# Wide matmuls for the rotary heads and the memory's keys in a decoder-layer kernel

## The diff under test

The twenty rotary jobs and the four MK jobs become wide. ScalarE moves the upper half of the bank to SBUF (`rope_move`), VectorE adds the lower half and thereby frees the bank (`rope_sum`); then follow the second half split, the two half copies (now from SBUF, to another buffer) and the three rotation operations. A new semaphore counts the finished rotations. For MK, ScalarE moves the upper half ahead of the merges, and VectorE adds and scales.

```diff
-            def turn(off, job, n_out):
+            def rope_move(off, job, n_turn):
                 act.wait_ge(half_done, off(2) + (2 * job + 2))
-                act.wait_ge(taken, off(1) + (BANKS + n_out))
-                src = bank[job % 4]
-                nc.scalar.activation(spare[0:64, 0, :], src[64:P, 0:T], ACT.Copy)
-                nc.scalar.activation(spare[64:P, 0, :], src[0:64, 0:T], ACT.Copy).then_inc(turned, 1)
+                act.wait_ge(rotated, off(1) + (n_turn + 1))
+                nc.scalar.activation(unturned, bank[job % 4][:, T:2 * T], ACT.Copy).then_inc(rope_moved, 1)
+            def turn(off, n_out):
+                act.wait_ge(taken, off(1) + (BANKS + n_out + 1))
+                nc.scalar.activation(swapped[0:64, :], unturned[64:P, :], ACT.Copy)
+                nc.scalar.activation(swapped[64:P, :], unturned[0:64, :], ACT.Copy).then_inc(turned, 1)
...
                     split(by(i), JOB_C + s + 2, 0)
-                    turn(by(i), JOB_C + s, OUT_C + s)
+                    rope_move(by(i), JOB_C + s, s)
                     if s == 1:
...
                     split(by(i), JOB_C + s + 2, 1)
+                    turn(by(i), OUT_C + s)
...
                 split(none, JOB_MK + s + 2, 0)
+                act.wait_ge(half_done, 2 * (JOB_MK + s) + 2)
+                act.wait_ge(taken, BANKS + OUT_MK + s)
+                act.wait_ge(rotated, 1 + 2 * HEADS_C + 2 * HEADS_A)
+                nc.scalar.activation(swapped, bank[s][:, T:2 * T], ACT.Copy).then_inc(wide_moved, 1)
                 if s == 2:
                     norm_factor(N_C, MIX_C * P, extra[3], F_C)
                 merge_high(2 * s)
...
-            def roped(off, slot, n_turn, n_out, job):
+            def rope_sum(off, n_turn, job):
                 done(off, job)
-                src = bank[job % 4]
+                dve.wait_ge(rope_moved, off(1) + (n_turn + 1))
+                tt(unturned, unturned, bank[job % 4][:, 0:T], ALU.add).then_inc(taken, 1)
+            def roped(off, slot, n_turn):
                 dve.wait_ge(turned, off(1) + (n_turn + 1))
-                tt(spare[:, 1, :], src[:, 0:T], rope[:, 0, :], ALU.mult).then_inc(rope_made, 1)
-                tt(spare[:, 0, :], spare[:, 0, :], rope[:, 1, :], ALU.mult).then_inc(rope_made, 1)
+                tt(unturned, unturned, rope[:, 0, :], ALU.mult).then_inc(rope_made, 1)
+                tt(swapped, swapped, rope[:, 1, :], ALU.mult).then_inc(rope_made, 1)
                 dve.wait_ge(rope_made, off(2) + (2 * n_turn + 2))
-                tt(slot, spare[:, 0, :], spare[:, 1, :], ALU.add).then_inc(taken, 1)
+                tt(slot, swapped, unturned, ALU.add).then_inc(rotated, 1)
...
                     split(by(i), JOB_C + s + 2, 0)
-                    roped(by(i), qk[:, i * 4 + (SLOT_C + s), :], s, OUT_C + s, JOB_C + s)
+                    rope_sum(by(i), s, JOB_C + s)
                     split(by(i), JOB_C + s + 2, 1)
+                    roped(by(i), qk[:, i * 4 + (SLOT_C + s), :], s)
                     if s == 0:
...
                 done(none, job)
-                tt(qk[:, SLOT_MK + s, :], bank[s][:, 0:T], factor[:, F_MEM, 0:T], ALU.mult).then_inc(taken, 1)
+                dve.wait_ge(wide_moved, 2 * HEADS_B + s + 1)
+                tt(swapped, swapped, bank[s][:, 0:T], ALU.add).then_inc(wide_added, 1)
+                dve.wait_ge(wide_added, 2 * HEADS_B + s + 1)
+                tt(qk[:, SLOT_MK + s, :], swapped, factor[:, F_MEM, 0:T], ALU.mult).then_inc(taken, 1)
...
-                    job_of(by(i), JOB_C + s, OUT_C + s, part_a, wide=False)
+                    job_of(by(i), JOB_C + s, OUT_C + s, part_a)
...
-                job_of(none, JOB_MK + s, OUT_MK + s, part_b, wide=False)
+                job_of(none, JOB_MK + s, OUT_MK + s, part_b)
```

More of the change, by code:

```diff
@@ L125, in build @@
         spare, squares = quad[:, 0:2, :], quad[:, 2:4, :]
+        unturned, swapped = quad[:, 0, :], quad[:, 3, :]
         acc = sb("acc", [P, T])
@@ L202, in build @@
         rope_ready, v_scaled = sem("rope_ready"), sem("v_scaled")
-        turned, rope_made = sem("turned"), sem("rope_made")
+        rope_moved, turned, rope_made, rotated = sem("rope_moved"), sem("turned"), sem("rope_made"), sem("rotated")
         held_ready, s_ready, t_ready, o_ready, o_taken = (
@@ L601, in _ @@
                     split(by(i), JOB_A + s + 2, 0)
-                    turn(by(i), JOB_A + s, OUT_A + s)
+                    rope_move(by(i), JOB_A + s, 2 * HEADS_C + s)
                     if s == 1:
@@ L609, in _ @@
                     split(by(i), JOB_A + s + 2, 1)
+                    turn(by(i), OUT_A + s)
                 act.wait_ge(o_ready, i + 5)
@@ L944, in _ @@
             dve.sem_inc(taken, BANKS)
+            dve.sem_inc(rotated, 1)
             for t in range(KT):
@@ L1021, in _ @@
                             tt(score[h], score[h], extra[2 + h][:, 0:CAUSAL], ALU.subtract).then_inc(logw_ready, 1)
-            dve.wait_ge(taken, BANKS + OUT_A)
+            dve.wait_ge(rotated, 1 + 2 * HEADS_C)
             with dve.Fori(0, HEADS_A // 2) as i:
@@ L1031, in _ @@
                     split(by(i), JOB_A + s + 2, 0)
-                    roped(by(i), qk[:, i * 8 + slot_a(s), :], 2 * HEADS_C + s, OUT_A + s, JOB_A + s)
+                    rope_sum(by(i), 2 * HEADS_C + s, JOB_A + s)
                     split(by(i), JOB_A + s + 2, 1)
+                    roped(by(i), qk[:, i * 8 + slot_a(s), :], 2 * HEADS_C + s)
                     if s == 0:
@@ L1076, in group_a @@
                     nc.vector.reciprocal(total[:, 0:4], total[:, 0:4]).then_inc(inv_a, 1)
-            dve.wait_ge(taken, BANKS + OUT_MK)
+            dve.wait_ge(rotated, 1 + 2 * HEADS_C + 2 * HEADS_A)
             for s in range(4):
@@ L1161, in _ @@
                 if s < 4:
-                    added(none, JOB_CQ + s, 2 * HEADS_B + s, qk[:, SLOT_CQ + s, :], factor[:, F_X1, 0:T])
+                    added(none, JOB_CQ + s, 2 * HEADS_B + CROSS + s, qk[:, SLOT_CQ + s, :], factor[:, F_X1, 0:T])
                 if s == 7:
@@ L1537, in _ @@
                 for s in range(4):
-                    job_of(by(i), JOB_A + s, OUT_A + s, part_a, wide=False)
+                    job_of(by(i), JOB_A + s, OUT_A + s, part_a)
                     if s == 0:
@@ L1563, in group_a @@
                     pe.wait_ge(o_taken, 1 + HEADS_B + MIX_C + 2 * i)
+                    pe.wait_ge(rotated, 1 + 2 * HEADS_C + 4 * (i + 1))
                     for h in range(2):
```

## What the kernel has to compute

```python
def apply_rope(x, cos, sin):
    x1, x2 = jnp.split(x, 2, axis=-1)
    return jnp.concatenate([x1 * cos - x2 * sin, x2 * cos + x1 * sin], axis=-1)

qkv = einsum('bsd,de->bse', rms_norm(x, g_mix), w_in)          # 16 heads of 128: q, k, v
o_a = moba_attention(apply_rope(q[:, :4]), apply_rope(k[:, :4]), v[:, :4])        # heads A
o_b = stick_breaking_attention(q[:, 4:10], k[:, 4:10], v[:, 4:10])                # heads B, no rotation
o_c = dilated_mixture(apply_rope(q[:, 10:]), apply_rope(k[:, 10:]), v[:, 10:])    # heads C
x = x + concat(rms_norm(o_a), rms_norm(o_b), rms_norm(o_c)) @ w_out
x = x + cross_attention(rms_norm(x), rms_norm(mem), w_q, w_kv, w_o)
```

## Baseline

| what | value |
|---|---|
| time, median of 3 runs | 1193.54 us (1193.24 to 1193.71) |
| the profiled execution | 1193.42 us, span 1191.6 us |
| TensorE (PE) busy | 1177.9 us, 99% |
| VectorE (DVE) busy | 898.7 us, 75% |
| ScalarE (ACT) busy | 644.1 us, 54% |
| GpSimd (POOL) busy | 167.6 us, 14% |
| granted TensorE clock | 0.997 |

### Its profile

One profiled execution on the slowest core, in us unless ns is written; L12 is line 12 of the kernel. 1 busy time (PEld: TensorE's weight loads), 2 busy tenths in 40 slices (PEclk: granted clock), 3 DMA queues, 4 the chain that ended last, 5 costly groups with the idle time before them and its releaser, 6 DMA issues.

```text
span 1191.6 us, 17496 instructions
## 1 busy us (share of the span) xinstructions
PE 1177.9 (99%) x6284; PEld 1014.3 (85%) x6284; DVE 898.7 (75%) x1080; ACT 644.1 (54%) x830; POOL 167.6 (14%) x169
## 2 busy tenths in 40 slices
PE   9999999999999999999999999999999999999996
PEld 7888899999988989888888888888888888888885
DVE  6658766786667967768887878878788878687764
ACT  6445545555555756655644565645465554476453
POOL 2907500030322503300000000000000000000043
PEclk9999999999999999999999999999999999999998
DMA  9664543344544444537446545646735645645631
GB/s 359 256 249 177 209 177 141 142 158 158 215 174 177 169 181 145 179 139 247 156 164 246 205 150 212 212 141 212 251 120 199 249 160 188 247 157 186 237 127 71
DMA packets 79122, 224.72 MB, mean 189 GB/s; under 512 B 3793, under 2 KB 4177, under 8 KB 68561
## 3 DMA queue, kind: packets, MB, share of 16 engines
q1 hardware_dynamic: 78336, 220.22, 51.8%
q10 hardware_dynamic: 720, 3.59, 0.8%
HBM read 221.69 MB, written 2.10 MB: 188 GB/s over the span
## 4 chain that ended last, share of the span: by engine, by line
PE 96%; DVE 1%; ACT 1%; issue 1%; DMA 1%; POOL 0%; SPq 0%; DVEq 0%; ACTq 0%
PE extra L1661 14%; PE extra L1663 14%; PE extra L1662 14%; PE banks L1414 5%; PE banks L1416 5%; PE banks L1415 5%; PE banks L1412 5%; PE banks L1409 5%; PE banks L1410 5%; PE banks L1455 3%; PE banks L1457 3%; PE banks L1456 3%; PE banks L1681 2%; PE banks L1682 2%; PE banks L1683 2%; PE extra L1683 2%
## 5 line engine op out<-in xcount | busy, mean ns | idle before, releaser
L740 ACT ACTIVATE w_high<-staged 128x1024 fp32r<-128x1024 f32 x282 | 295.3, 1058 | 250.8 <-PE extra L1663 213.4
L1198 DVE TENSOR_TENSOR w_low<-staged,w_high 128x1024 fp32r<-128x1024 f32 x282 | 342.0, 1226 | 105.0 <-ACT w_high L740 103.4
L904 DVE TENSOR_TENSOR w_low<-staged,w_high 128x1024 fp32r<-128x1024 f32 x151 | 196.7, 1307 | 91.3 <-ACT w_high L478 87.3
L478 ACT ACTIVATE w_high<-staged 128x1024 fp32r<-128x1024 f32 x144 | 151.3, 1057 | 125.7 <-PE banks L1457 47.5
L1661 PE MATMUL extra<-w_high,part_a 128*128 128x512 f32 x400 | 156.8, 392 | 0.0
L1663 PE MATMUL extra<-w_high,part_a 128*128 128x512 f32 x400 | 155.8, 389 | 0.0
L1662 PE MATMUL extra<-w_low,part_a 128*128 128x512 f32 x400 | 155.7, 389 | 0.0
L1661 PE MATMUL extra<-w_high,part_b 128*128 128x512 f32 x336 | 132.0, 393 | 0.0
L1663 PE MATMUL extra<-w_high,part_b 128*128 128x512 f32 x336 | 130.9, 390 | 0.0
L1662 PE MATMUL extra<-w_low,part_b 128*128 128x512 f32 x336 | 130.8, 389 | 0.0
L1414 PE MATMUL banks<-part_a,w_high 128*128 128x256 f32 x384 | 110.1, 287 | 0.1
(11 more groups left out here) (254 smaller groups left out, 2286.3 us busy)
## 6 DMA issues: line engine op xcount, KB each, us to landing
staged<-in_wup SPq DMA_DIRECT2D x64, 1024.0 KB, 5.1
staged<-in_wdown SPq DMA_DIRECT2D x64, 1024.0 KB, 5.1
staged<-in_wqk SPq DMA_DIRECT2D x32, 1024.0 KB, 4.8
staged<-in_wv SPq DMA_DIRECT2D x12, 1024.0 KB, 5.0
staged<-in_wbc SPq DMA_DIRECT2D x8, 1024.0 KB, 5.3
staged<-in_wmk SPq DMA_DIRECT2D x4, 1024.0 KB, 4.7
staged<-in_woa SPq DMA_DIRECT2D x4, 1024.0 KB, 4.7
staged<-in_wcq SPq DMA_DIRECT2D x4, 1024.0 KB, 4.8
```

The lines of the kernel that those rows point to most:

```text
L478: nc.scalar.activation(w_high[:, job % 2, cols], staged[:, job % 4, cols], ACT.Copy).then_inc(high_ready, 1)
L740: nc.scalar.activation(half_4d(w_high, h), src, ACT.Copy).then_inc(high_ready, made)
L904: tt(w_low[:, job % 2, cols], staged[:, job % 4, cols], f32(w_high[:, job % 2, cols]), ALU.subtract).then_inc(low_ready, 1)
L1198: tt(half_4d(w_low, h), src, f32(half_4d(w_high, h)), ALU.subtract).then_inc(low_ready, made)
```

## A guess before measuring

TensorE was taken to bound the stretch: -4.4 us from wide jobs, +2.2 (A groups), +2.3 (C groups) and +2.8 (MK) of waits give +2.9, so 1196.3 us, between 1191.5 and 1199.0.

## Measured

| | before | after |
|---|---|---|
| median of 7 runs | 1193.49 us | 1197.41 us |
| profiled span | 1191.6 us | 1195.9 us |
| TensorE busy, matmuls | 1177.9 us, 6284 | 1175.3 us, 5900 |

The account below looks back on a forecast made before the run.

Parts of the forecast that it names:

- The sum: Whole kernel: 4.4 us of gain against waits of 2.2, 2.3 and 2.8 us, +2.9 us in all.
- The gain of a wide job: TensorE's jobs: a wide one takes 5.57 us, a narrow one 5.75; about 0.18 us from each of 24.
- The C groups: Behind the second job, the moved rotation uses up some 0.3 us of slack: TensorE waits 0.75 us in each of three.
- The A groups: No slack between VectorE's scaling and the transposes, so the moved rotation makes TensorE wait 1.1 us in each of two.
- The prediction's own working: Three rotation operations of about 0.45 us each, less some 0.4 from ScalarE: the result comes about 0.95 us later.
- The transposes behind the third job of the memory's keys: In MK, ScalarE waits for the third job before the norm's logarithm, which the transposes need: 1.0 us.
- The start of the output projection: Last merges start only after the fourth MK job, then two GpSimd subtractions of 1.07 us follow: 1.8 us.
- The strongest counter-argument: Unseen slack in the engines' queues absorbs the waits, the full 4.4 us remain: 1189.1 us; faster was given 0.11.

## Afterwards

### Why the prediction was right, and where its sizes were off

The main cause is the order of the new operations in the queues of VectorE and ScalarE. The wide matmuls save about 4.2 us of TensorE's time, but the operations that TensorE waits for come so much later that its waits grow from 0.6 to 7.2 us in the profile's list. They cost some 8 us more than before: a row of the list counts from the end of the last matmul ahead, while without a wait the next piece starts before that end, so what a wait costs is taken from start to start of the matmuls around it. With the rotation put behind the operations that TensorE waits for, the kernel took 1192.27 us instead of 1197.41; with ScalarE's move for the memory's keys put behind the norm's logarithm and the merges as well, 1189.50, against 1193.39 before on that chip. So the gain of the wide jobs is real, all added operations fit beside it, and the order alone takes it away.

- **The prediction said** 1196.3 us, slower than before, as a gain of 4.4 us by wide jobs and 7.3 us of new waits. Measured: 1197.41 us. Direction and main mechanism, operations put ahead of those that TensorE waits for, were right. The sum came out 1.0 us too low (+2.9 against +3.9), and it is as near as that partly by luck, because two of the waits were put too high, two too low, and one was missing.
- **The gain of a wide job** was put at 0.18 us. Without waits on either side a C group of four jobs takes 26.68 us wide and 27.41 narrow, 0.18 for each job; a single job of heads A gives 5.75 - 5.59 = 0.16. So 24 jobs give about 4.2 us; the predicted 4.4 is a little more than 24 times 0.18. The gain is small for a job that drops a third of its matmuls, because the columns stay the same. Two input tiles take 0.72 us as six matmuls of 256 columns, and 0.70 us as two of 512 and two of 256.
- **The C groups** were to wait 0.75 us each. A group takes 27.51 us in the changed kernel and 26.68 with the rotation behind: 0.83 lost. The row of waits says 0.6 for each.
- **The A groups** were to wait 1.1 us more each. The row says 1.2, 0.9 more than the 0.3 that was there before; by the period it is 0.95 (28.68 us after 28.43, though four wide jobs are 0.7 shorter). So TensorE already stood still a little in these groups, where the prediction saw no visible gap. That A had no slack was read from VectorE's scaling ending just ahead of TensorE's start, and it held: with the rotation moved behind the scaling an A group's period fell to 27.40, 1.0 below that of the kernel before. The prediction's own working gives 0.95 us for this delay, and 0.65 in the C groups; where the last 0.1 or so comes from it does not say.
- **The first A group's scores** were not priced at all. Copies that they need stand in VectorE's queue behind the last C job's rotation, and TensorE waits 0.23 us by the row, about 0.5 from start to start. The narrow kernel with nothing but the rotation moved has the same wait (0.7 us), the kernel before has none.
- **The transposes behind the third job of the memory's keys** were to wait 1.0 us, because ScalarE would wait for this job, to move its upper half, before it takes the norm's logarithm. TensorE waited 1.7 us by the row, about 1.9 from start to start (2.12 us between the two matmuls below, where 0.23 is the step without a wait). This is the term most under-sized, and its reason held only in part, as the timeline of the changed kernel shows:

```profile
323.84 0.40 PE L1432 MATMUL banks<-part_b,w_high 128*128 128x512 f32 x1
...
325.96 0.85 PE L1503 MATMUL extra<-square,values 128*128 128x128 f32 x6 [1.72 <-ACT factor L495]
...
325.10 0.36 ACT L658 ACTIVATE quad<-banks 128x256 f32<-128x256 f32 x1
325.36 0.46 ACT L495 ACTIVATE factor<-extra,eps 128x256 f32<-128x256 f32 x1
```

The job ends at 324.24, and ScalarE reaches the move (L658) only at 325.10, with no idle time in front: it did not wait for the job, it was late. Behind every job of this stage the move also stands ahead of ScalarE's merges and second half split, so the softmax of heads A runs later through the whole stage: its scaling on ScalarE begins at 322.75 instead of 319.96, 2.8 us later, of which 1.6 came in with the stage's start. With the move put behind the logarithm and the merges 0.6 us of the wait stayed.

- **The start of the output projection** was to wait 1.8 us for the last merges behind the fourth job, and waited 1.2 by the row, 1.4 from start to start (from the outputs ahead of it to its first matmul 2.65 us, against 1.23 in the kernel of 1189.50 us). The chain was the right one; GpSimd's two subtractions, priced at 1.07 us each, together took 1.59.
- **The sum, by what was measured from start to start:** 2.5 us in the C groups, 1.9 in the A groups, 0.5 at the first A group's scores, 1.9 and 1.4 at the memory's keys, less 4.2 of gain, is +4.0, against +3.9 measured.
- **The strongest counter-argument**, that slack would absorb the waits and the time would be 1189.1 us, did not come about with this order. It is nearly the time (1189.50) that the kernel has once the order is right.
- **The narrow kernel with the rotation moved and nothing else** took 1200.48 us, 7.1 more than before: the position needs no wide job to do its harm. In the changed kernel it is softened by the move that replaces two copies ahead of the exponentials (ScalarE's next split starts 0.42 us earlier); that part was read from the trace and not tried by itself.

Open: 0.6 us of the wait at the third job of the memory's keys and the wait at the first A group's scores are still there in the kernel of 1189.50 us, and no order without them was tried.

### What to carry to other kernels

When an engine that runs in program order gets an operation that nobody waits for soon, put it behind the operations that another engine is about to wait for, even if its data are ready earlier; find those by looking for releasers that end within some tenths of a microsecond of the start they release (here 0.04 us in the A groups). Splitting one sequence into an early part (free the bank) and a late part (the rest) is only as good as the place of the late part. Price a change of matmul shape by the measured step of both shapes in the same trace, not by the count of matmuls, and a wait from start to start of the matmuls around it, not by the idle time in the profile alone.

### What the runs showed of the hardware

The number of matmuls costs little by itself. At a granted clock of 1.00 (the level of 2.4 GHz) in both stretches, narrow matmuls (256 columns) follow each other every 0.12 us:

```profile
270.25 0.28 PE L1414 MATMUL banks<-part_a,w_high 128*128 128x256 f32 x1
270.37 0.28 PE L1415 MATMUL banks<-part_a,w_high 128*128 128x256 f32 x1
```

In the wide jobs the pattern of two input tiles repeats after 0.70 us:

```profile
165.50 0.40 PE L1429 MATMUL banks<-part_a,w_high 128*128 128x512 f32 x1
165.73 0.40 PE L1430 MATMUL banks<-part_a,w_low 128*128 128x256 f32 x2
165.97 0.40 PE L1432 MATMUL banks<-part_a,w_high 128*128 128x512 f32 x1
166.20 0.39 PE L1429 MATMUL banks<-part_a,w_high 128*128 128x512 f32 x1
```

Two matmuls, with their weight loads, less in 1536 columns are worth 0.02 us, about 0.01 for each. The Trainium skill, "TensorE: Matmul & The Clock Gate", section "Back-to-back issue gap", gives for an isolated matmul the columns at 2.4 GHz plus 2.5 ns; by that two matmuls fewer would save 5 ns (an estimate from that page), where these rows show some 20. The same section gives about 131 ns as the sustained step of 512 columns beside weight loads; here a matmul of 512 columns is followed by the next after 0.23 us, so the trace of this kernel, with its 4-byte operands, disagrees, and the measured steps decide.
